# Another order of softmax pieces in TensorE's queue around the state chain of a hybrid decoder trunk

## The chip, the cores and the metric

The kernel is one program on one NeuronCore of a Trainium2 chip (five engines: TensorE or PE, VectorE or DVE, ScalarE or ACT, GpSimd or POOL, SyncE or SP, which issues most DMAs). The metric is the device time of one execution in microseconds, as the median of the runs.

## What is computed

Two layers of a decoder trunk, 256 tokens by 1024 columns, all float32. Each layer: a modulated norm, one input projection, three groups of heads side by side, one output projection, then a mixture of experts. The two groups that this change touches are the softmax heads (scores, mask, exponential, values) and the RWKV-7 heads, whose recurrence over the tokens is, cut to its core:

```python
def _rwkv7_step(state, inp):
    r_t, w_t, k_t, v_t, kk_t, a_t = inp
    sa = jnp.einsum('bhvk,bhk->bhv', state, -kk_t)
    state = (state * w_t[:, :, None, :] + sa[..., None] * (kk_t * a_t)[:, :, None, :]
             + v_t[..., None] * k_t[:, :, None, :])
    return state, jnp.einsum('bhvk,bhk->bhv', state, r_t)
...
    y = ((y - mean) * lax.rsqrt(var + GN_EPS)).reshape(B, S, RWKV_WIDTH) * ln_w + ln_b
    bonus = (jnp.sum(rh * kh * r_k, axis=-1, keepdims=True) * vh).reshape(B, S, RWKV_WIDTH)
    return ((y + bonus) * g).astype(feat.dtype)
...
        mix = jnp.concatenate([rms_norm(o_nsa, norm_nsa_out[l]), rms_norm(o_moba, norm_moba_out[l]), o_rwkv], axis=-1)
        x = x + g1 * (mix @ w_out[l])
```

## The kernel before

Every engine has a program of its own, written out by hand, and semaphores join them. TensorE's results go through eight PSUM banks in turn. `bank_plan(l)` lists for a layer every bank filling in the order in which TensorE makes it, with the engine that empties it ("a" ScalarE, "v" VectorE); a filling waits until the one eight places before it is emptied. In the middle of that list stands `mixed_steps(l)`: an order of steps (kind, number) over which TensorE, ScalarE and VectorE each loop, every engine doing its share of a step when its turn comes. So this list alone sets the order of the work on three engines.

The softmax heads are 16 units in 8 pairs. S p: TensorE makes the scores of pair p into two banks (`scores`, L1002), VectorE scales, masks and takes the maximum (L2083), ScalarE the exponentials (L1498). T p: TensorE transposes them (`scores_T`, by L711), ScalarE copies them out (L1503). O p: TensorE multiplies by the values (`values`, L1021 to L1023), VectorE weights the result and adds it in (L2091 to L2101).

The RWKV-7 heads go by chunks of 64 tokens, so four chunks. After a triangular inverse (steps x, t, w1, tw) the state goes from chunk to chunk. Step u c: TensorE makes TA times state (L1082), VectorE adds Ub into Um (L2124). Step g c, for c below 3: TensorE makes the chunk's contribution to the state (L1094, L1095), after it has waited for VectorE's u; VectorE adds the old state (L2127) and scales by the decay (L2129); the next u waits for that. I call this the state chain.

Behind the chain TensorE makes ys (L1106, the states' part of the output) and yu (L1116, L1118, the chunks' own part) in two banks each. ScalarE copies ys into yT (L1515, L1516), waits for the last softmax values and sums their squares (L1382). VectorE adds yu into yT (L2138), turns the sums of squares into mean squares (L1804), GpSimd takes the inverse root (L1648), VectorE scales the attention rows (L2141, L2143) and signals `s_o`. TensorE meanwhile makes the next layer's modulation rows (`next_rows(2)`, L756) in layer 0, and in layer 1 `unread("mT0", 2)`: two products whose result nobody reads (L790). Then come the transposes mT of the attention rows (L711), the head sums gm of yT (L892), which wait for yu, and the output products (L1149), which read eight tiles of activations: five from mT, three from the RWKV-7 rows (`s_mixT`, VectorE's L2170).

The waits that hold the chain on TensorE, in words of the code:

```python
                        if n == 0:
                            emptied(l, "ta1")
                        else:
                            pe.wait_ge(s_st, l * (NCH - 1) + n)
...
                        b = fill(l, f"g{n}s")
                        emptied(l, f"u{n}1")
```

Of the kernel before, what the change touches and what calls it, by code (L numbers as in the profile page):

```python
# [26 lines left out]
P = 128  # L27
# [75 lines left out]
def mixed_steps(l):  # L103
# [11 lines left out]
    for c in range(NCH):  # L115
        order += [("u", c)]
        if c == 0:
            order += [("S", p), ("T", p - 1)]
        elif c == 1:
            order += [("T", p), ("O", p - 1)]  # L120
        elif c == 2:
            order += [("O", p)]
        if c < NCH - 1:
            order += [("g", c)]
            if c == 0:
                order += [("O", p - 2)]
# [8 lines left out]
def step_banks(step):  # L135
# [14 lines left out]
    if kind == "u":  # L150
        return [(f"u{n}{b}", "v") for b in range(2)]
    if kind == "g":
        return [(f"g{n}s", "v")]
# [22 lines left out]
def trunk(nc, x, c, positions, w_mod, b_mod, norm_mix, norm_ffn, w_in, phi_w1, phi_w2, phi_pos,  # L176
          mu, w_up, w0, a_up, a0, g_up, k_k, k_a, r_k, ln_w, ln_b, nsa_out, moba_out, w_out,
          w_router, router_bias, moe_g, moe_u, moe_d, norm_final, table, out):
    with ExitStack() as ctx:  # L179
# [501 lines left out]
        def _(pe):  # L681
# [6 lines left out]
            def emptied(l, name):  # L688

                drained(pe, l, name)  # L690
                hold()
# [25 lines left out]
            for l in range(DEPTH):  # L717
# [294 lines left out]
                def values(p):  # L1012

                    for h in range(2):
                        u = 2 * p + h
                        _, _, _, v, _ = head_of(u)
                        b = fill(l, f"O{u}")
                        emptied(l, f"T{u}")
                        hold()
                        PTs = PT_of[p % 2][:, h]  # L1020
                        mm(b[:, 0:HD], PTs[:, 0:P], v(0), start=True, stop=True)  # L1021
                        mm(b[:, HD:2 * HD], PTs[:, P:2 * P], v(0), start=True, stop=False)
                        done(f"O{u}", mm(b[:, HD:2 * HD], PTs[:, 2 * P:3 * P], v(1), start=False, stop=True))  # L1023

                emptied(l, "qk4")
                for kind, n in mixed_steps(l):
# [8 lines left out]
                    elif kind == "O":  # L1035
                        values(n)
# [84 lines left out]
                if l == DEPTH - 1:  # L1121
                    unread("mT0", 2)
# [589 lines left out]
        def _(dve):  # L1712
# [70 lines left out]
            for l in range(DEPTH):  # L1783
# [288 lines left out]
                for kind, n in mixed_steps(l):  # L2072
# [14 lines left out]
                    elif kind == "O":  # L2087
                        for u in (2 * n, 2 * n + 1):
# [46 lines left out]
                for c2 in range(2):  # L2135
                    b = take(f"yu{c2}")
                    y4 = yT.rearrange("p i (t c s) -> p c t i s", t=TB, c=2)[:, c2]
                    free(tt(y4, b[:, 0:RW].rearrange("p (t i s) -> p t i s", t=TB, i=3), y4, ALU.add))  # L2138
                mean_square(1, 2, [(2, 4, NSA_W), (4, 6, MOBA_W)])
# [6 lines left out]
                ins.then_inc(s_o, 1)  # L2146

# [287 lines left out]
```

## Time and profile before

| what | us |
|---|---|
| median of 3 runs | 904.75 |
| runs | 899.89, 905.48, 904.75 |
| profiled execution | 898.01 |
| its span | 895.9 |
| PE busy in it | 822.0 (92%) |
| DVE busy | 649.6 (73%) |
| ACT busy | 383.2 (43%) |
| POOL busy | 66.6 (7%) |

The profile shows one execution, whose own time stands beside its span; busy shares are means over stages with different limits. "PEclk" is the share of full speed that the chip granted TensorE, 1.00 for 2.4 GHz and 0.50 for 1.2. "PEld" is TensorE's loading of weights, whose starts are a good clock for its order; a float32 product counts as two instructions in the trace and as one in the lists of order below.

### The profile page before, as it was taken

The numbers are of one execution on the slowest core, as the hardware profiler recorded it, in microseconds if no ns is written. First come the engines' busy times: TensorE is split into PE (matmuls) and PEld (weight loads), VectorE is DVE, ScalarE is ACT, GpSimd is POOL, SyncE is SP. The second block draws the span as 40 slices with busy tenths as digits, with TensorE's granted clock in tenths as the row PEclk, the third lists the DMA queues.
The fourth block names the chain that finished last, engine by engine and source line by source line (L and its number), as shares of the span: only waits on it lengthen the run. The fifth ranks groups of instructions, "written<-read, shape, count | busy, mean of one in ns | idle before, by whom it ended". The sixth has DMA issues, their size and how long they took to land. (4 is left out here: it accounts for less than half of the span.)

```text
span 895.9 us, 15915 instructions
## 1 busy us (share of the span) xinstructions
PE 822.0 (92%) x5991; PEld 614.0 (69%) x5991; DVE 649.6 (73%) x1280; ACT 383.2 (43%) x686; POOL 66.6 (7%) x75
## 2 busy tenths in 40 slices
PE   3899989999898889999989999999989899999994
PEld 0587765688753767777757876568874377787773
DVE  2367986555475798999858769865537589999974
ACT  2201201345233587787621110144523367877751
POOL 0000231310000000000000023131000100000000
PEclk9899989999899899999999999999979999999998
DMA  8999966820025289999788947720000529999951
GB/s 315 377 318 298 367 219 238 304 98 2 3 95 195 88 296 362 350 359 363 247 285 267 337 165 261 282 95 3 4 1 1 187 67 308 360 354 346 364 201 48
DMA packets 135433, 197.76 MB, mean 221 GB/s; under 512 B 14272, under 2 KB 87730, under 8 KB 135346
## 3 DMA queue, kind: packets, MB, share of 16 engines
q1 hardware_dynamic: 134194, 195.50, 63.2%
q10 hardware_dynamic: 1152, 1.05, 0.5%
q8 instruction: 61, 1.00, 0.5%
q14 instruction: 26, 0.21, 0.1%
HBM read 194.44 MB, written 1.05 MB: 218 GB/s over the span
## 5 line engine op out<-in xcount | busy, mean ns | idle before, releaser
L2183 DVE TENSOR_TENSOR gate_up_low<-weight_ring,gate_up_high 128x1024 fp32r<-128x1024 f32 x128 | 150.4, 1219 | 11.0 <-ACT gate_up_high L1533 7.4
L1533 ACT ACTIVATE gate_up_high<-weight_ring 128x1024 fp32r<-128x1024 f32 x128 | 131.3, 1056 | 57.1 <-DMA weight_ring<-in_moe_w_up_dram 43.7
L1232 PE MATMUL bank<-gate_up_high,slot_T_high 128*128 128x512 f32 x256 | 103.8, 406 | 2.6 <-DVE gate_up_low L2183 2.1
L1233 PE MATMUL bank<-gate_up_low,slot_T_high 128*128 128x512 f32 x256 | 101.0, 395 | 0.0
L1234 PE MATMUL bank<-gate_up_high,slot_T_low 128*128 128x512 f32 x256 | 100.9, 394 | 0.0
L824 PE MATMUL bank<-activations_T,weight_ring 128*128 128x256 f32 x416 | 93.3, 387 | 4.2 <-ACT activations_T L1420 2.6
L843 PE MATMUL bank<-weight_ring,activations_T 128*128 128x384 f32 (+2 forms) x256 | 95.1, 526 | 0.8 <-DMA weight_ring<-in_w_in_dram 0.8
L824 PEld LDWEIGHTS bank<-activations_T,weight_ring 128*128 128x128 f32 x416 | 80.3, 194 | 16.0 <-issue 4.4
L843 PEld LDWEIGHTS bank<-weight_ring,activations_T 128*128 128x128 f32 x256 | 48.2, 193 | 40.5 <-issue 17.1
L2183 DVE TENSOR_TENSOR down_low<-weight_ring,down_high 128x1024 fp32r<-128x1024 f32 x64 | 75.6, 1222 | 0.0
L1539 ACT ACTIVATE down_high<-weight_ring 128x1024 fp32r<-128x1024 f32 x64 | 67.7, 1057 | 14.4 <-DMA weight_ring<-in_moe_w_down_dram 14.4
L1232 PE MATMUL bank<-down_high,hidden_T_high 128*128 128x512 f32 x128 | 51.5, 403 | 7.4 <-DVE hidden_T_low L2324 7.2
L1232 PEld LDWEIGHTS bank<-gate_up_high,slot_T_high 128*128 128x128 f32 x256 | 48.1, 188 | 14.1 <-DVE gate_up_low L2183 3.0
L1234 PEld LDWEIGHTS bank<-gate_up_high,slot_T_low 128*128 128x128 f32 x256 | 48.1, 188 | 11.4
L1149 PE MATMUL bank<-weight_ring,activations_T 128*128 128x512 f32 x128 | 55.6, 592 | 0.0
L1233 PEld LDWEIGHTS bank<-gate_up_low,slot_T_high 128*128 128x128 f32 x256 | 48.2, 188 | 9.8
L1233 PE MATMUL bank<-down_low,hidden_T_high 128*128 128x512 f32 x128 | 50.4, 394 | 0.0
L1234 PE MATMUL bank<-down_high,hidden_T_low 128*128 128x512 f32 x128 | 50.2, 392 | 0.0
L1648 POOL TENSOR_TENSOR norm_stats<-norm_stats,minus_half 128x1 f32<-128x1 f32 (+2 forms) x10 | 7.6, 762 | 547.0 <-DVE norm_stats L1781 367.9
L1768 DVE SCALAR_TENSOR_TENSOR slot_T<-modulation_ring,silu_c,slot_T 128x512 f32<-128x512 f32 x56 | 42.3, 756 | 3.3 <-DMA modulation_ring<-in_w_mod_dram 1.4
L1768 DVE SCALAR_TENSOR_TENSOR modulation_acc<-modulation_ring,silu_c,modulation_acc 128x512 f32<-128x512 f32 x56 | 42.1, 752 | 2.7 <-DMA modulation_ring<-in_w_mod_dram 0.8
L1149 PEld LDWEIGHTS bank<-weight_ring,activations_T 128*128 128x128 f32 x128 | 24.2, 190 | 28.8 <-issue 28.7
(351 smaller groups left out, 1365.0 us busy)
## 6 DMA issues: line engine op xcount, KB each, us to landing
modulation_ring<-in_w_mod_dram SPq DMA_DIRECT2D x44, 1024.0 KB, 6.5
weight_ring<-in_moe_w_gate_dram SPq DMA_DIRECT2D x64, 512.0 KB, 4.8
weight_ring<-in_moe_w_up_dram SPq DMA_DIRECT2D x64, 512.0 KB, 6.0
weight_ring<-in_moe_w_down_dram SPq DMA_DIRECT2D x32, 1024.0 KB, 6.2
weight_ring<-in_w_in_dram SPq DMA_DIRECT2D x9, 2048.0 KB, 11.2
weight_ring<-in_w_out_dram SPq DMA_DIRECT2D x4, 2048.0 KB, 10.7
weight_ring<-in_w_mod_dram SPq DMA_DIRECT2D x4, 1024.0 KB, 11.8
weight_ring<-in_w_in_dram SPq DMA_DIRECT2D x2, 1608.0 KB, 10.8
```

Source lines behind the costliest of these rows:

```text
L824: last = mm(b[:, at:at + SEQ], ring[:, r, k, c0:c0 + P], actT[:, k, :], start=k == 0, stop=k == KD - 1)
L843: last = mm(b[:, 0:n], actT[:, k, t * P:(t + 1) * P], ring[:, r, k, c0:c0 + n], start=k == 0, stop=k == KD - 1)
L1149: last = mm(b[:], actT[:, k, t * P:(t + 1) * P], ring[:, 1 + half, k, :], start=k == 0, stop=k == KD - 1)
L1232: mm(out_, a_hi, b_hi, start=start, stop=False)
L1233: mm(out_, a_hi, b_lo, start=False, stop=False)
L1234: return mm(out_, a_lo, b_hi, start=False, stop=stop)
L1533: A(parts(gu_hi[j], 4 * c)[part], parts(ring[:, j], 4 * c)[part], ACT.Copy).then_inc(s_guhi[c], 1)
L1539: A(parts(dn_hi[j])[part], parts(ring[:, 2], 4 * j)[part], ACT.Copy).then_inc(s_dhi, 1)
L1648: return g.tensor_tensor(src, src, mhalf[:].to_broadcast([P, w]), ALU.pow)
L1768: ins = stt(o, w[:, k], sc, o, ALU.mult, ALU.add)
L2183: tt(lo, w, hi.bitcast(F32), ALU.subtract).then_inc(lo_sem, 1)
```

## The change

The tail of `mixed_steps` (pair number p is 7 there) is written out anew. In short, with T 6 the transposes of pair 6 and V 12, V 13 the two heads of pair 6's values:

before: u0, S7, T6, g0, O5, u1, T7, O6, g1, u2, O7, g2, u3

now: u0, S7, g0, T6, u1, O5, g1, T7, u2, V12, g2, V13, u3, O7

A step kind V is added, which does one head where O does two, on TensorE and on VectorE. VectorE's addition of the second half of yu moves from ahead of the mean squares to behind `s_o`. In layer 1 one of two dummy products ahead of mT goes.

```diff
--- before.py
+++ after.py
@@ -112,18 +112,8 @@
         p += 1
     order += [("w1", 0), ("S", p), ("T", p - 1), ("tw", 0), ("O", p - 2)]
     p += 1
-    for c in range(NCH):
-        order += [("u", c)]
-        if c == 0:
-            order += [("S", p), ("T", p - 1)]
-        elif c == 1:
-            order += [("T", p), ("O", p - 1)]
-        elif c == 2:
-            order += [("O", p)]
-        if c < NCH - 1:
-            order += [("g", c)]
-            if c == 0:
-                order += [("O", p - 2)]
+    order += [("u", 0), ("S", p), ("g", 0), ("T", p - 1), ("u", 1), ("O", p - 2), ("g", 1), ("T", p), ("u", 2)]
+    order += [("V", 2 * p - 2), ("g", 2), ("V", 2 * p - 1), ("u", 3), ("O", p)]
     assert p == PAIRED - 1
     order = [(k, n) for k, n in order if k not in "STO" or n >= 0]
     if l < DEPTH - 1:
@@ -149,6 +139,8 @@
         return [("ub0", "a"), ("ub1", "a"), ("ta0", "a"), ("ta1", "a")]
     if kind == "u":
         return [(f"u{n}{b}", "v") for b in range(2)]
+    if kind == "V":
+        return [(f"O{n}", "v")]
     if kind == "g":
         return [(f"g{n}s", "v")]
     return [(f"{kind}{2 * n + h}", "a" if kind == "T" else "v") for h in range(2)]
@@ -1009,18 +1001,16 @@
                         pe.wait_ge(s_ex, l * 16 + 2 * p + h + 1)
                         transposes(l, f"T{2 * p + h}", [(n * P, S_of[p % 2][:, h, n * P:(n + 1) * P]) for n in range(3)])
 
-                def values(p):
-
-                    for h in range(2):
-                        u = 2 * p + h
-                        _, _, _, v, _ = head_of(u)
-                        b = fill(l, f"O{u}")
-                        emptied(l, f"T{u}")
-                        hold()
-                        PTs = PT_of[p % 2][:, h]
-                        mm(b[:, 0:HD], PTs[:, 0:P], v(0), start=True, stop=True)
-                        mm(b[:, HD:2 * HD], PTs[:, P:2 * P], v(0), start=True, stop=False)
-                        done(f"O{u}", mm(b[:, HD:2 * HD], PTs[:, 2 * P:3 * P], v(1), start=False, stop=True))
+                def values(u):
+
+                    _, _, _, v, _ = head_of(u)
+                    b = fill(l, f"O{u}")
+                    emptied(l, f"T{u}")
+                    hold()
+                    PTs = PT_of[u // 2 % 2][:, u % 2]
+                    mm(b[:, 0:HD], PTs[:, 0:P], v(0), start=True, stop=True)
+                    mm(b[:, HD:2 * HD], PTs[:, P:2 * P], v(0), start=True, stop=False)
+                    done(f"O{u}", mm(b[:, HD:2 * HD], PTs[:, 2 * P:3 * P], v(1), start=False, stop=True))
 
                 emptied(l, "qk4")
                 for kind, n in mixed_steps(l):
@@ -1033,6 +1023,8 @@
                     elif kind == "T":
                         scores_T(n)
                     elif kind == "O":
+                        values(2 * n), values(2 * n + 1)
+                    elif kind == "V":
                         values(n)
                     elif kind == "x":
                         pe.wait_ge(s_mask, l * len(LEVELS) + n + 1)
@@ -1119,7 +1111,7 @@
                     done(f"yu{c2}", last)
                 next_rows(2)
                 if l == DEPTH - 1:
-                    unread("mT0", 2)
+                    unread("mT0", 1)
                 pe.wait_ge(s_o, l + 1)
                 srcs = [lambda t, i=i: onsa[:, t, i * P:(i + 1) * P] for i in range(3)] \
                     + [lambda t, i=i: omob[:, t, i * P:(i + 1) * P] for i in range(2)]
@@ -2084,8 +2076,8 @@
                                                              scale=-SCALE, scalar=3e38, op0=ALU.add, op1=ALU.min,
                                                              accum_out=amx[:, t, j:j + 1])
                             free(ins)
-                    elif kind == "O":
-                        for u in (2 * n, 2 * n + 1):
+                    elif kind in "OV":
+                        for u in (2 * n, 2 * n + 1) if kind == "O" else (n,):
                             branch, h = head_of(u)[4]
                             b = take(f"O{u}")
                             d(v.reciprocal(awt[:, u, :], asm[:, u, :]))
@@ -2132,10 +2124,13 @@
                 drained(dve, l, "O15")
                 dve.sem_inc(s_on, 1)
                 drained(dve, l, "ys1")
-                for c2 in range(2):
+                def y_sum(c2):
+
                     b = take(f"yu{c2}")
                     y4 = yT.rearrange("p i (t c s) -> p c t i s", t=TB, c=2)[:, c2]
                     free(tt(y4, b[:, 0:RW].rearrange("p (t i s) -> p t i s", t=TB, i=3), y4, ALU.add))
+
+                y_sum(0)
                 mean_square(1, 2, [(2, 4, NSA_W), (4, 6, MOBA_W)])
                 for t in range(TB):
                     d(ts(onsa[:, t], onsa[:, t], stat[:, 2 + t:3 + t], None, ALU.mult))
@@ -2144,6 +2139,7 @@
                     if t == 0:
                         d(ins)
                 ins.then_inc(s_o, 1)
+                y_sum(1)
 
                 drained(dve, l, "yu1")
                 yf, sf, rf_ = (z.rearrange("p i t -> p (i t)") for z in (yT, ysq, big[:, 5]))
```

TensorE, start of the chain in layer 0, before (line numbers are those of each kernel; in the changed one a line stands 8 to 10 lower here): L1082 is u 0, L1002 S 7, L711 T 6, L1094 the first of g 0.

```order
110 L1082 MATMUL bank<-rwkv_state,rwkv_T 64x64 x6
111 L1002 MATMUL bank<-attention_room 128x128 x2
112 L1002 MATMUL bank<-attention_room 128x256 x2
113 L711 MATMUL bank<-shape_constants,attention_room 128x128 x6
114 L1094 MATMUL bank<-rwkv_rows 64x64
```

The same place now: L1074 is u, L994 S 7, L1086 and L1087 g 0.

```order
110 L1074 MATMUL bank<-rwkv_state,rwkv_T 64x64 x6
111 L994 MATMUL bank<-attention_room 128x128 x2
112 L994 MATMUL bank<-attention_room 128x256 x2
113 L1086 MATMUL bank<-rwkv_rows 64x64
114 L1087 MATMUL bank<-rwkv_spare,rwkv_rows 64x64
```

And the end of g 0 now, with T 6 (L703) and u 1 behind it:

```order
123 L1086 MATMUL bank<-rwkv_rows 64x64
124 L1087 MATMUL bank<-rwkv_spare,rwkv_rows 64x64
125 L703 MATMUL bank<-shape_constants,attention_room 128x128 x6
126 L1074 MATMUL bank<-rwkv_state,rwkv_T 64x64 x6
127 L1011 MATMUL bank<-attention_room 128x64
```

So T 6 has moved from ahead of g 0 to behind it.

TensorE, end of the chain in layer 0, before: the last products of g 2, u 3, ys (L1106), the first of yu.

```order
169 L1094 MATMUL bank<-rwkv_rows 64x64
170 L1095 MATMUL bank<-rwkv_spare,rwkv_rows 64x64
171 L1082 MATMUL bank<-rwkv_state,rwkv_T 64x64 x6
172 L1106 MATMUL bank<-rwkv_T,rwkv_state 64x64 x24
173 L1116 MATMUL bank<-rwkv_features_T,rwkv_rows 64x64
174 L1118 MATMUL bank<-rwkv_features_T,rwkv_spare 64x64
```

Now, from the last products of g 2: V 13 (L1011 to L1013), u 3, O 7 (two heads), ys.

```order
161 L1087 MATMUL bank<-rwkv_spare,rwkv_rows 64x64
162 L1011 MATMUL bank<-attention_room 128x64
163 L1012 MATMUL bank<-attention_room 128x64
164 L1013 MATMUL bank<-attention_room 128x64
165 L1074 MATMUL bank<-rwkv_state,rwkv_T 64x64 x6
166 L1011 MATMUL bank<-attention_room 128x64
167 L1012 MATMUL bank<-attention_room 128x64
168 L1013 MATMUL bank<-attention_room 128x64
169 L1011 MATMUL bank<-attention_room 128x64
170 L1012 MATMUL bank<-attention_room 128x64
171 L1013 MATMUL bank<-attention_room 128x64
172 L1098 MATMUL bank<-rwkv_T,rwkv_state 64x64 x24
```

O 7 stood ahead of g 2 and now stands between u 3 and ys; V 13 is in the wait before u 3.

VectorE, end of the chain in layer 0, before: O 7's two heads (L2091, L2101), the state (L2127, L2129), u 3 (L2124), both halves of yu (L2138 x2), mean squares, scaling, gm.

```order
255 L2091 RECIPROCAL softmax_weight<-softmax_sum 128x2
256 L2101 TENSOR_SCALAR attention_room<-bank,softmax_weight 128x64 x2
257 L2091 RECIPROCAL softmax_weight<-softmax_sum 128x2
258 L2101 TENSOR_SCALAR attention_room<-bank,softmax_weight 128x64 x2
259 L2127 TENSOR_TENSOR state_sum<-bank,rwkv_state 128x192
260 L2129 TENSOR_TENSOR rwkv_state<-state_sum,chunk_decay 128x192
261 L2124 TENSOR_TENSOR rwkv_spare<-bank,rwkv_T 64x192 x2
262 L2138 TENSOR_TENSOR rwkv_features_T<-bank,rwkv_features_T 128x2x3x64 x2
263 L1804 TENSOR_SCALAR norm_stats<-norm_stats 128x2 x2
264 L2141 TENSOR_SCALAR attention_room<-attention_room,norm_stats 128x384 x2
265 L2143 TENSOR_SCALAR attention_room<-attention_room,norm_stats 128x256 x2
266 L2152 SCALAR_TENSOR_TENSOR rwkv_features_T<-bank,rwkv_features_T 128x512
```

And now:

```order
257 L2116 TENSOR_TENSOR rwkv_spare<-bank,rwkv_T 64x192 x2
258 L2083 RECIPROCAL softmax_weight<-softmax_sum 128x2
259 L2093 TENSOR_SCALAR attention_room<-bank,softmax_weight 128x64 x2
260 L2083 RECIPROCAL softmax_weight<-softmax_sum 128x2
261 L2093 TENSOR_SCALAR attention_room<-bank,softmax_weight 128x64 x2
262 L2131 TENSOR_TENSOR rwkv_features_T<-bank,rwkv_features_T 128x2x3x64
263 L1796 TENSOR_SCALAR norm_stats<-norm_stats 128x2 x2
264 L2136 TENSOR_SCALAR attention_room<-attention_room,norm_stats 128x384 x2
265 L2138 TENSOR_SCALAR attention_room<-attention_room,norm_stats 128x256 x2
266 L2131 TENSOR_TENSOR rwkv_features_T<-bank,rwkv_features_T 128x2x3x64
267 L2148 SCALAR_TENSOR_TENSOR rwkv_features_T<-bank,rwkv_features_T 128x512
```

O 7's heads come after u 3; of yu's two halves one stands ahead of the mean squares (L1796) and one behind the scaling (L2136, L2138).

## Rows read from the trace of the kernel before

**Rows 1.** Timeline of layer 0's chain: start us, us, engine line, tiles [idle before].
```profile
222.11 0.59 PEld L1082 LDWEIGHTS bank<-rwkv_state,rwkv_T 64*64 64x64 f32 x12 [0.36 <-issue]
...
222.76 0.52 PEld L1002 LDWEIGHTS bank<-attention_room 64*128 64x128 f32 x8
...
223.62 0.64 PEld L711 LDWEIGHTS bank<-shape_constants,attention_room 128*128 128x128 f32 x6 [0.33 <-issue]
...
224.43 0.19 PEld L1094 LDWEIGHTS bank<-rwkv_rows 64*64 64x64 f32 x2 [0.16 <-issue]
...
225.78 0.30 PEld L1021 LDWEIGHTS bank<-attention_room 128*128 128x128 f32 x2
...
227.27 0.59 PEld L1082 LDWEIGHTS bank<-rwkv_state,rwkv_T 64*64 64x64 f32 x12
...
230.02 0.19 PEld L1094 LDWEIGHTS bank<-rwkv_rows 64*64 64x64 f32 x2
...
232.35 0.59 PEld L1082 LDWEIGHTS bank<-rwkv_state,rwkv_T 64*64 64x64 f32 x12 [1.04 <-issue]
...
233.03 0.61 DVE L2124 TENSOR_TENSOR rwkv_spare<-bank,rwkv_T 64x192 f32<-64x192 f32 x2 [0.79 <-PE bank L1082]
...
238.35 0.63 DVE L2124 TENSOR_TENSOR rwkv_spare<-bank,rwkv_T 64x192 f32<-64x192 f32 x2 [1.12 <-PE bank L1082]
...
239.25 2.67 PEld L1106 LDWEIGHTS bank<-rwkv_T,rwkv_state 64*64 64x64 f32 x48 [0.92 <-issue]
```

**Rows 2.** The same of layer 1: start of the chain, of ys, of mT.
```profile
643.00 0.59 PEld L1082 LDWEIGHTS bank<-rwkv_state,rwkv_T 64*64 64x64 f32 x12 [0.36 <-issue]
...
660.94 2.67 PEld L1106 LDWEIGHTS bank<-rwkv_T,rwkv_state 64*64 64x64 f32 x48 [0.92 <-issue]
...
670.52 1.28 PE L711 MATMUL bank<-shape_constants,attention_room 128*128 128x128 f32 x10 [1.39 <-DVE attention_room L2143]
```

**Rows 3.** Stretches: length; busy PE, PEld, DVE, ACT, POOL; granted clock, DMA share, GB/s.
```profile
220.00:230.00 10.00, 9.75 (x118) 8.76 (x114) 6.60 (x33) 5.32 (x17) 0.00 (x0) 1.00 0.01 2
...
235.00:242.00 7.00, 5.30 (x82) 4.98 (x82) 1.63 (x6) 0.60 (x1) 0.00 (x0) 0.51 0.00 0
...
246.00:248.00 2.00, 0.68 (x8) 0.00 (x0) 1.28 (x4) 0.60 (x1) 0.68 (x1) 1.00 0.43 86
...
655.00:666.00 11.00, 9.30 (x150) 8.87 (x150) 2.47 (x9) 2.67 (x9) 0.00 (x0) 0.53 0.01 1
...
668.00:670.00 2.00, 1.13 (x3) 0.19 (x1) 0.90 (x3) 0.00 (x0) 1.02 (x1) 1.00 0.00 0
```

**Rows 4.** Timeline of layer 0 behind the chain.
```profile
241.30 0.60 ACT L1515 ACTIVATE rwkv_features_T<-bank 128x512 f32<-128x512 f32 x1 [11.91 <-PE bank L1106]
...
244.58 0.19 ACT L1382 ACTIVATION_READ_ACCUMULATOR attention_room<-attention_room 128x1 f32 x1
...
245.34 0.23 DVE L1804 TENSOR_SCALAR norm_stats<-norm_stats 128x2 f32<-128x2 f32 x2
...
248.13 1.28 PE L711 MATMUL bank<-shape_constants,attention_room 128*128 128x128 f32 x10 [1.45 <-DVE attention_room L2143]
```

**Rows 5.** Timeline of layer 0: dense 64 x 64 products at full clock.
```profile
218.95 1.31 PEld L1068 LDWEIGHTS bank<-rwkv_T,rwkv_rows 64*64 64x64 f32 x47
```

**Rows 6.** Timeline of layer 1: dummy products, second y_sum.
```profile
667.15 1.98 PE L790 MATMUL bank<-shape_constants 128*128 128x512 f32 x4
...
667.26 0.56 DVE L2138 TENSOR_TENSOR rwkv_features_T<-bank,rwkv_features_T 128x384 f32<-128x384 f32 x1 [0.64 <-PE bank L1118]
```

**Rows 7.** Busy time by stretch, around a full stop of TensorE.
```profile
120.00:123.00 3.00, 0.43 (x2) 0.00 (x0) 2.93 (x4) 0.00 (x0) 3.00 (x4) 0.92 1.05 388
...
122.00:130.00 8.00, 6.93 (x70) 5.42 (x71) 5.35 (x18) 0.23 (x1) 3.34 (x6) 0.57 0.31 113
```

**Rows 8.** Timeline of layer 0: output products, VectorE's last input to them.
```profile
254.51 20.76 PE L1149 MATMUL bank<-weight_ring,activations_T 128*128 128x512 f32 x48
...
264.28 0.96 DVE L2170 TENSOR_TENSOR activations_T<-rwkv_features_T,rwkv_T 128x768 f32<-128x768 f32 x1
```

## The prediction

> **What bounds the kernel now.** Read the granted clock and TensorE's busy time first, then the order of time around the state chain. TensorE is the engine that is hardly ever free, and one that waits for a short answer of another engine stands in the path. The chain is such a place: TensorE computes u (chunk c), VectorE adds it into Um, TensorE computes g, VectorE folds it into the state, and only then can the next u start. Whatever stands in TensorE's queue between two of these steps is free as long as it is shorter than the answer, and is paid in full beyond that. In layer 0 the chain takes from 222.11 to 239.25, 17.14 us from u 0 to the first product of ys [rows 1]; in layer 1 from 643.00 to 660.94, 17.94 us [rows 2].
>
> What each piece costs TensorE, from one start to the next in [rows 1]: u 0.65 us (222.11 to 222.76), a pair of scores S 0.86 (to 223.62), a pair of transposes T 0.81 (to 224.43), g 1.35 (to 225.78), the value products of a pair (O) 1.49 (to 227.27), so about 0.75 for one head. What the answers cost: from u to when TensorE can go on, 0.68 until VectorE starts (232.35 to 233.03) + 0.61 of work + 0.27 for the handoff (VectorE's 0.63 from 238.35 ends at 238.98, TensorE goes on at 239.25) = 1.56. From g to the next u, 2.33 (230.02 to 232.35, with nothing put in between).
>
> **The second thing in these rows is the clock.** It falls inside the chain, in both layers: 1.00 granted from 220 to 230, but 0.51 from 235 to 242 and 0.53 from 655 to 666 [rows 3], so there TensorE runs at 1.2 instead of 2.4 GHz, for some 7 and 10 us. So the end of g 2, u 3, ys and a part of yu run slow. TensorE had stood 1.04 us before u 2 [rows 1].
>
> **The change, part by part.** (1) The new order of the chain. No product is added or taken away; T 6 moves behind g 0, O 5 behind u 1, T 7 behind g 1, the two heads of O 6 part (one behind u 2, one behind g 2), O 7 goes behind u 3. Each step is now the longer of the answer and of TensorE's own pieces, with full clock:
> u 0 to g 0: max(1.56; 0.65 + 0.86) = 1.56 (before 2.32).
> g 0 to u 1: max(2.33; 1.35 + 0.81) = 2.33.
> u 1 to g 1: 0.65 + 1.49 = 2.14, since O 5 is a pair and longer than the answer.
> g 1 to u 2: max(2.33; 2.16) = 2.33.
> u 2 to g 2: max(1.56; 1.40) = 1.56.
> g 2 to u 3: max(2.33; 2.10) = 2.33.
> u 3 to ys: 0.65 + 1.49 = 2.14.
> Sum 14.39 us. That is 2.75 less than layer 0's 17.14 and 3.55 less than layer 1's 17.94. Part of it is the slow clock that g 2 and u 3 have now; if the clock is kept, it goes.
>
> Queues behind the moved pieces: VectorE has the drain of S 7 (four passes, some 1.3 us) between u 0 and g 0's sum. It starts when S is filled, near 223.9 in the old timing, and ends near 225.1; g 0 is filled near the same time (it would start at 223.67 and takes 1.35). So it is hidden, with nothing to spare; 0.3 us each layer is what it may cost. ScalarE's copy of T 6 still stands behind the exponentials of pair 7, but its reader, the first head of O 6, comes over 4 us later. The drains of the single heads on VectorE are 0.65 us each and lie between two answers; O 7's drains end near 237.2, before ScalarE asks for the attention rows. SP's queue has no transfer that waits on one of these steps; GpSimd's only wait behind them is the norm, below. I count these at nothing, since each lies inside an answer that is longer.
>
> (2) Behind the chain. The 48 instructions of ys take 2.67 us now at the low clock [rows 1] and the same number of the same 64 x 64 shape 1.31 to 1.34 at full clock (47 in 1.31, [rows 5]). The next that ends last is not TensorE but ScalarE: it copies ys, then squares the attention rows, from 241.30 to 244.77 (244.58 + 0.19); mean_square follows on VectorE at 245.34, after y_sum of both halves, then GpSimd, VectorE's scaling, and the transposes mT at 248.13 [rows 4]. From the start of ys to mT that is 8.88 us in layer 0 and, from 660.94 to 670.52, 9.58 in layer 1 [rows 2]. With full clock and y_sum(1) taken out of the way: ys filled and ScalarE started after 1.20 (two thirds of 1.4, plus the same 0.27), its copies and squares 3.25 (3.47 less its 0.26 wait between the two copies, rounded), 0.08 of handoff, and 2.79 from the norm to mT (245.34 to 248.13) = 7.32. So 1.56 less in layer 0 and 2.26 in layer 1. About 0.5 and 1.1 of these are y_sum(1), which now follows the scaling: in layer 1 it starts at 667.26, after VectorE has waited 0.64 for yu, and takes 0.56 [rows 6]. Its new place costs nothing: its reader is the head sum gm, after 1.1 us of transposes.
>
> (3) One dummy product less before mT in layer 1. The two take 1.98 us from 667.15 and leave TensorE idle for 1.39 before 670.52; the clock stays at 1.00 [rows 2, 3, 6]. Now the dummy ends near 1.0 us after yu and TensorE idles about 2 us. Its own time is off the path. Its price is the clock, which the trace doesn't show for this place. The nearest low stretch behind a full stop of this kind is that at 122: TensorE was busy 0.43 of 3 us, and the next 8 have 0.57 granted, some 7 us at 1.2 GHz [rows 7]. Behind mT such a stretch would slow the head sums and the first output products, which run at 0.43 us each (20.76 us for 48, [rows 8]); 7 us at half speed lose 3.4. So 0 to 3.4 us; I take 1.2, nearer to nothing, as the stop at 670 and that at 246 to 248 (0.68 of 2.00 busy, clock 1.00) [rows 3] kept the clock.
>
> Does a gain here reach the end? Yes: the output products start as soon as TensorE gets there, run back to back for over 20 us, and what their later rows need, VectorE's row at 264.28, is done some 6 us before they come to it [rows 8]. The weights are then loaded on signals of these products, so the expert stage moves as a whole.
>
> **The sum.** 2.75 + 1.56 in layer 0, 3.55 + 2.26 in layer 1: 10.1 us; less 1.2 for the dummy: 8.9. The profiled execution took 898.01 us around its span of 895.9, 0.7% under the median of 904.75; I carry the difference over to the median: 895.8 us. A measurement of this kernel tells about 1%, 9.0 us, from no change, so the forecast lies on that line.
>
> **Rivals.** (a) The clock still falls in a chain. For it: the filler is thin (products of 64 columns, transposes), and the fall came where there was filler on one side. Against: in the new order the stops left are 0.05, 0.17, 0.17, 0.16 and 0.23 us by the sums above, where now there is one of about 1 us before u 2 and, in the same way, others before u 3 and ys. Then u 3, O 7 and ys run slow: O 7 at half speed costs 1.5 more, u 3 0.35, ys 1.3. One layer: gain about 7, 897.8. Both: gain about 3.5, 901.2.
> The Trainium skill ("TensorE: Matmul & The Clock Gate", section "A second HAM failure mode: psum-queue depth-cycling") speaks for this rival: a TensorE that stops briefly and often between groups of products swings between its two clocks. By that rule both chains would fall and the time would be (a)'s second figure; by the row of 220 to 230, where TensorE is busy 9.75 of 10 us with the same kinds of pieces in turn and keeps 1.00 [rows 3], it would be the forecast.
>
> (b) The single dummy costs its full 3.4 us and nothing else goes wrong: 898.0. With no cost at all: 894.6.
>
> (c) The gain is eaten behind the chain: a transfer or a low stretch after the router lands worse, by as much as was won. The expert stage is near a balance of TensorE, VectorE and DMA, so an early start could just wait for weights. Against it: their loads are issued on the same signals. Gain 0 to 3: 903.
>
> (d) Slower than before: the clock falls at the start of the chain, before g 0, and stays low for all of it. The pieces then take twice their time: (0.65 x 4 + 0.86 + 0.81 x 2 + 1.35 x 3 + 1.49 x 3) = 13.6, so up to 27.2 less the overlap with answers, some 24 us for 17.1. That is 6.5 us lost per layer, less 0.5 to 1.1 for y_sum: in both layers about 11, 916. It decides when the fall comes before u 1; from 222 to 230 nothing in the order up to g 0 gets thinner, so it is unlikely.
>
> **Chances.** Forecast (chains keep the clock, dummy between its bounds) 0.60; (a) in one layer 0.15, in both 0.09; (c) 0.11; (d) 0.05. (b) lies inside the first. Range 891 to 901.5: below, the whole 10.1 with one of the other low stretches of 7 us gone; above, (a) in both. Faster by over 1%: two thirds of the first case, 0.40, and a little of (a): 0.42. Slower by over 1%: 0.04. Within: 0.54.
>
> **What would show it.** In the changed profile: u 0 to ys 14.4 us in both layers; g 0 right behind S 7; no low clock between u 0 and the end of yu; ys in 1.4; mT 21.7 after u 0; y_sum(1) behind the scaling; TensorE idle about 2 us before mT of layer 1, and its clock behind that. Wrong it would be if the clock is low in the chain, or if VectorE starts the state sum late because of S 7's or a head's drain.

## The result and the profile after

| | before | after |
|---|---|---|
| median of the timed executions | 903.29 us (899.89 to 905.48, 4) | 889.38 us (887.37 to 889.88, 4) |
| profiled execution | 898.01, span 895.9 | 887.37, span 885.3 |
| mean granted clock of the profiled execution | 0.970 | 0.981 |

The ratio is 0.9858 with an interval of 0.9823 to 0.9894: 13.9 us or 1.4% faster. The forecast was 895.8 us in 891.0 to 901.5. The direction is right, but the gain is 5 us larger than the 8.9 that the sum gave, and the time lies 1.6 us below the range. Of the 6.4 us between forecast and result 1.5 are chance: the median of the kernel before was 904.75 when the forecast was made and is 903.29 with one more execution.

The page of the changed kernel, busy time of the engines and the granted clock in 40 slices of 22 us:

```profile
PE 817.5 (92%) x5989; PEld 608.2 (69%) x5989; DVE 649.9 (73%) x1280; ACT 383.5 (43%) x686; POOL 66.7 (8%) x75
...
PEclk9899999999999899999999999999999899999998
```

The chains lie in the 10th and 11th and in the 29th and 30th slice, and the clock reads 9 in all four.

**Layer 0's chain**, the changed kernel's timeline (start us, us, engine line, tiles, idle before), beside [rows 1]:

```profile
219.81 0.59 PEld L1074 LDWEIGHTS bank<-rwkv_state,rwkv_T 64*64 64x64 f32 x12 [0.36 <-issue]
...
220.47 0.52 PEld L994 LDWEIGHTS bank<-attention_room 64*128 64x128 f32 x8
...
221.32 0.19 PEld L1086 LDWEIGHTS bank<-rwkv_rows 64*64 64x64 f32 x2 [0.33 <-issue]
...
222.68 0.65 PEld L703 LDWEIGHTS bank<-shape_constants,attention_room 128*128 128x128 f32 x6
...
222.79 0.36 DVE L2119 TENSOR_TENSOR state_sum<-bank,rwkv_state 128x192 f32<-128x192 f32 x1
...
223.66 0.59 PEld L1074 LDWEIGHTS bank<-rwkv_state,rwkv_T 64*64 64x64 f32 x12 [0.33 <-issue]
...
228.13 0.59 PEld L1074 LDWEIGHTS bank<-rwkv_state,rwkv_T 64*64 64x64 f32 x12 [0.34 <-issue]
...
231.94 0.59 PEld L1074 LDWEIGHTS bank<-rwkv_state,rwkv_T 64*64 64x64 f32 x12 [0.23 <-issue]
...
234.08 1.48 PEld L1098 LDWEIGHTS bank<-rwkv_T,rwkv_state 64*64 64x64 f32 x48
...
238.19 0.19 ACT L1374 ACTIVATION_READ_ACCUMULATOR attention_room<-attention_room 128x1 f32 x1
...
238.45 0.24 DVE L1796 TENSOR_SCALAR norm_stats<-norm_stats 128x2 f32<-128x2 f32 x2 [0.65 <-ACTq L1511]
...
241.26 1.28 PE L703 MATMUL bank<-shape_constants,attention_room 128*128 128x128 f32 x10 [0.99 <-DVE attention_room L2138]
```

From u 0 to ys are 14.27 us (219.81 to 234.08), where before it took 17.14 [rows 1]; no stop ahead of a u is over 0.36, where before there was one of 1.04 ahead of u 2. (A stop is here the idle time of the weight loads, the number in brackets.) g 0 is filled near 222.67 (221.32 + 1.35), and VectorE starts its sum at 222.79, with no idle time of its own ahead of it: the drain of S 7 ends just in time, and u 1 comes 2.34 us behind g 0, where the forecast said 2.33. ys takes 1.48 instead of 2.67, and from ys to mT it is 7.15.

**Layer 1**, start of u 0, of ys, the dummy product, mT, to be read beside [rows 2, 6]:

```profile
638.07 0.59 PEld L1074 LDWEIGHTS bank<-rwkv_state,rwkv_T 64*64 64x64 f32 x12 [0.36 <-issue]
...
652.35 1.48 PEld L1098 LDWEIGHTS bank<-rwkv_T,rwkv_state 64*64 64x64 f32 x48
...
656.92 1.12 PE L782 MATMUL bank<-shape_constants 128*128 128x512 f32 x2
...
659.49 1.07 PEld L703 LDWEIGHTS bank<-shape_constants,attention_room 128*128 128x128 f32 x10 [2.28 <-issue]
659.52 1.28 PE L703 MATMUL bank<-shape_constants,attention_room 128*128 128x128 f32 x10 [1.48 <-DVE attention_room L2138]
```

**Both chains and the place behind mT of layer 0** (columns as in [rows 3]):

```profile
219.00:241.00 22.00, 20.64 (x342) 17.43 (x340) 13.23 (x57) 7.61 (x25) 1.03 (x1) 1.00 0.03 6
246.00:251.00 5.00, 5.00 (x12) 2.59 (x12) 3.58 (x4) 0.00 (x0) 0.00 (x0) 0.66 0.11 38
638.00:660.00 22.00, 20.03 (x327) 17.62 (x328) 13.15 (x55) 6.49 (x22) 1.03 (x1) 1.00 0.01 3
```

The clock is whole in both chains. The two spans differ by 10.6 us, and the stretches of the chains up to mT differ by as much. From u 0 to mT, each taken by its weight loads:

| u 0 to mT, us | profile of before | forecast | profile after |
|---|---|---|---|
| layer 0 | 25.99 | 21.7 | 21.42 |
| layer 1 | 27.49 | 21.7 | 21.42 |

That is 4.57 + 6.07 = 10.64 us. So between the two profiled executions the sum was right, and yet the medians are 13.9 us apart. That, and what of the gain belongs to the clock, is what the experiments are about.

### The profile page after: what moved, and what is told of

It is laid out like the page before. It is cut to its first block and busy times, and to the rows that moved or that the text cites. A ratio compares the mean times of both kernels' runs of the same rounds, so it can differ in the third digit from the quotient of the medians.

```text
span 885.3 us, 15911 instructions
## 1 busy us (share of the span) xinstructions
PE 817.5 (92%) x5989; PEld 608.2 (69%) x5989; DVE 649.9 (73%) x1280; ACT 383.5 (43%) x686; POOL 66.7 (8%) x75
## 5 line engine op out<-in xcount | busy, mean ns | idle before, releaser
L2179 DVE TENSOR_TENSOR gate_up_low<-weight_ring,gate_up_high 128x1024 fp32r<-128x1024 f32 x128 | 150.3, 1218 | 10.6 <-ACT gate_up_high L1525 7.0
## 6 DMA issues: line engine op xcount, KB each, us to landing
weight_ring<-in_w_in_dram SPq DMA_DIRECT2D x2, 1608.0 KB, 10.8
```

Of the source, the lines that this page charges most:

```text
L2179: tt(lo, w, hi.bitcast(F32), ALU.subtract).then_inc(lo_sem, 1)
```

## The experiments

In the texts of expectation, the changed kernel is the one whose result stands above. Each experiment has the runs of the kernel before on its own chip beside it.

**1. The new order alone.** The changed order of the chain with both y_sum halves ahead of the mean squares and two dummy products, as before:

```diff
-    for c in range(NCH):
-        order += [("u", c)]
...
+    order += [("u", 0), ("S", p), ("g", 0), ("T", p - 1), ("u", 1), ("O", p - 2), ("g", 1), ("T", p), ("u", 2)]
+    order += [("V", 2 * p - 2), ("g", 2), ("V", 2 * p - 1), ("u", 3), ("O", p)]
```

> The new order of the chain alone: both halves of yu are added ahead of the mean squares again, and both dummy products stand before mT in layer 1. My theory (waits filled, and the clock kept because of it, local gains as summed): u 0 to ys 14.3 us in both layers, clock 1.00 from u 0 to the end of yu, u 0 to mT about 22.0 instead of 21.4, so 9 to 10 us under before in the profile and 12 to 13 us in the median. Rival (the dummy or the moved sum did part of what the median won over the forecast): the median gains 9 or less here.

Measured: 890.9 us (888.5 to 893.4, 6 executions) against 903.2 (23): 0.9871, 0.9836 to 0.9906. From u 0 to ys 14.27 and 14.28, to mT 21.89 and 22.46, which is 0.47 and 1.04 more than in the changed kernel: the price of y_sum(1)'s old place, forecast as 0.5 and 1.1. The order brings 12 of the 14 us by itself. One expectation missed: this profile (891.29 us) is 6.7 us shorter than that of before and not 9 to 10. The chains are 9.1 us shorter, but outside them TensorE ran at 1.2 GHz for 41.2 us here and for 35.3 before.

**2. The old order with its clock kept.** The rival that the shorter waits count, and not the clock, is taken apart by filling the waits with products that nobody reads, ahead of u 2, u 3 and ys:

```diff
-                def unread(name, n):
+                def unread(name, n, w=512):
...
+                        if n >= 2:
+                            unread(f"u{n}0", 1, 384)
...
+                unread("ys0", 1, 384)
```

> The kernel before in its own order, with one dummy product of 384 columns (some 0.65 us, result unread) in the wait before u 2, before u 3 and before ys, in both layers; they fit in these waits of about 1 us. If the clock falls in the chain because of these stops (my theory), it is kept here: u 0 to ys 16.3 us instead of 17.1 and 17.9, ys in 1.4, and u 0 to mT some 2 us shorter in layer 0 and 3 in layer 1, together 4 to 6 us under before. If the clock has another cause, it falls near where it fell, and the time is that of before within 1 us, or slower by what the dummies don't fit in.

Measured: 892.45 us (889.62 to 894.16, 6) against 903.2: 0.9887, 0.9852 to 0.9922. The stretches of both chains:

```profile
220.00:245.00 25.00, 23.09 (x350) 18.50 (x350) 13.86 (x58) 7.69 (x25) 1.03 (x1) 1.00 0.06 14
641.00:666.00 25.00, 23.16 (x338) 18.78 (x338) 13.86 (x58) 7.20 (x24) 1.02 (x1) 1.00 0.01 2
```

A dummy product in layer 0's wait, and the u 2 that follows it:

```profile
230.14 0.91 PE L790 MATMUL bank<-shape_constants 128*128 128x384 f32 x2
231.12 0.59 PEld L1084 LDWEIGHTS bank<-rwkv_state,rwkv_T 64*64 64x64 f32 x12 [0.68 <-issue]
```

From u 0 to ys 16.3 us, as expected, and to mT 23.9 in both layers, 2.1 and 3.6 less than in the profile of before: 5.7 us. But the median fell by 10.8 (7.0 to 13.4 by the interval). The clock alone brings about three quarters of the change's gain, and, by the medians, nearly twice what the profile of before leaves room for. So the low clock of that profile was not typical of its kernel. The rest, 3.1 us by the medians, is what the order, y_sum and the dummy bring at full clock; by the profiles it is 892.74 less 887.37, 5.4 us, of which 4.96 lie between u 0 and mT.

**3. y_sum(1) behind the scaling, alone**, in the old order:

```diff
-                for c2 in range(2):
+                def y_sum(c2):
...
+                y_sum(0)
...
+                y_sum(1)
```

> The kernel before with the second half of yu added behind the scaling, nothing else. By the rows 0.5 us in layer 0 and 1.1 in layer 1, together 1.6 us; the chain and its clock as before. If the median gains over 3 us, the sum was mis-sized here.

Measured: 901.08 us (896.25 to 904.52, 12) against 903.2: 0.9977, 0.9952 to 1.0002. The point is 2.1 us and the interval just reaches no change; the prediction's 0.5 + 1.1 lies inside. Its profile gave what was to count for more:

```profile
233.00:250.00 17.00, 15.30 (x201) 11.82 (x201) 4.91 (x17) 3.12 (x10) 1.03 (x1) 0.51 0.05 7
660.00:677.00 17.00, 15.30 (x189) 12.63 (x189) 4.62 (x17) 3.12 (x10) 1.02 (x1) 0.50 0.01 2
```

With the old order the clock was low for 17 us in each layer, from the chain to mT, in this execution (904.5 us), not for 7 and 10 as in [rows 3].

**4. One dummy product instead of two, alone**, in the old order:

```diff
-                    unread("mT0", 2)
+                    unread("mT0", 1)
```

> The kernel before with one dummy product less before mT in layer 1, nothing else. If the dummy guards the clock: a low stretch behind mT in layer 1 in some executions, 0 to 3.4 us slower. If it guards nothing: the time of before, and the products' own time off the path. A gain over 1 us would be against both.

Measured: 904.36 us (899.25 to 908.92, 12) against 903.2: 1.0017, 0.9991 to 1.0044. There is no gain, and a price is neither shown by the median nor excluded: the interval reaches 4.0 us. Four of the twelve executions (906.73 to 908.92 us, clock 0.955 to 0.958) are longer than the longest of the 56 of the kernel before on record beside the experiments, 905.66. So in some executions the second dummy does seem to be worth something. The profiled one, of 899.39 us, shows no low clock behind mT of layer 1. It shows something else, at u 2, u 3 and ys of layer 0:

```profile
229.78 0.59 PEld L1082 LDWEIGHTS bank<-rwkv_state,rwkv_T 64*64 64x64 f32 x12 [1.04 <-issue]
...
234.25 0.59 PEld L1082 LDWEIGHTS bank<-rwkv_state,rwkv_T 64*64 64x64 f32 x12 [1.04 <-issue]
...
235.82 2.37 PEld L1106 LDWEIGHTS bank<-rwkv_T,rwkv_state 64*64 64x64 f32 x48 [0.98 <-issue]
```

```profile
219.00:236.00 17.00, 14.02 (x184) 12.62 (x185) 11.04 (x49) 3.75 (x13) 0.00 (x0) 1.00 0.01 2
```

Here the clock stayed whole through two stops of 1.04 us and fell only behind the third. A stop of about 1 us does not lower the clock every time.

**5 and 6. The changed kernel with two dummies, and with none.** What the one that is left is worth where mT now stands:

```diff
-                    unread("mT0", 1)
+                    unread("mT0", 2)
```

> The changed kernel with both dummy products before mT in layer 1, as before. If the single dummy let the clock fall behind mT in some executions (the forecast's price, 0 to 3.4 us), this one is faster than the changed kernel by up to 3.4 us, most likely 1. If dummies guard nothing at this place, it is the same as the changed kernel, 889.4, within 1 us: they end before the attention rows are ready.

```diff
-                if l == DEPTH - 1:
-                    unread("mT0", 1)
```

> The changed kernel without any dummy product before mT. TensorE then stands about 3 us there. If a stop of this length costs the clock, a low stretch follows mT in most executions and the time is 1 to 3 us over the changed kernel's 889.4. If not, the same within 1 us.

Measured against 901.6 us (11): with two 888.02 (883.15 to 890.64, 5), 0.9854, 0.983 to 0.9879; with none 889.25 (886.35 to 889.4, 4), 0.9862, 0.9836 to 0.9888. Neither can be told from the changed kernel's 0.9858. Without a dummy the profile does show the price that was feared. TensorE's clock falls within its stop of 2.26 us ahead of mT of layer 1 and stays low behind it:

```profile
657.00:661.00 4.00, 3.42 (x12) 2.87 (x13) 0.90 (x3) 2.26 (x6) 0.00 (x0) 0.57 0.00 0
```

but 4 us at 0.57 lose 1.7 us at most, and that is within what these medians can tell apart.

**7. One stop put back.** The changed kernel with O 6 as a pair ahead of g 2 again, so that nothing stands between g 2 and u 3:

```diff
-    order += [("V", 2 * p - 2), ("g", 2), ("V", 2 * p - 1), ("u", 3), ("O", p)]
+    order += [("O", p - 1), ("g", 2), ("u", 3), ("O", p)]
```

> The changed kernel, but with the values of pair 6 as a pair in the wait before g 2, and nothing in the wait before u 3. By the durations: u 2 to g 2 0.65 + 1.49 = 2.14 instead of 1.56 (1.45 was measured for the 0.81 of T there), so 0.6 us longer per layer, 1.2 us in all, if the clock is kept. If the empty wait of about 1 us before u 3 alone is enough to lose the clock, ys and yu run slow and it costs 3 us per layer or more: 895 and over.

Measured: 893.26 us (889.61 to 899.33, 6) against 901.6: 0.9907, 0.9873 to 0.994. The timeline at u 3 and ys of layer 0, and the stretches:

```profile
233.12 0.59 PEld L1074 LDWEIGHTS bank<-rwkv_state,rwkv_T 64*64 64x64 f32 x12 [1.04 <-issue]
...
236.50 2.64 PEld L1098 LDWEIGHTS bank<-rwkv_T,rwkv_state 64*64 64x64 f32 x48
```

```profile
220.00:233.00 13.00, 11.70 (x153) 10.29 (x152) 8.93 (x40) 3.53 (x13) 0.00 (x0) 1.00 0.01 2
233.00:240.00 7.00, 6.85 (x89) 6.70 (x91) 1.92 (x8) 1.22 (x3) 0.00 (x0) 0.56 0.01 2
653.00:660.00 7.00, 6.07 (x66) 5.72 (x65) 2.63 (x10) 0.00 (x0) 0.00 (x0) 0.55 0.01 2
```

A single stop of 1.04 us is back, and with it the fall, in both layers: some 0.7 us behind the end of the stop in layer 0 (233 to 234 still has 0.92) and within it in layer 1 (653 to 654 has 0.84). TensorE is then busy 6.85 of 7 us in layer 0 and still granted only 0.56. The stretch up to mT grows to 24.53 and 24.87 us, by 6.6 us together. Of these 0.7 us a layer is the longer step itself (u 2 to u 3 4.48 instead of 3.81), the rest the clock. The median did not reach the 895 that was expected for a clock lost each time, and the executions spread widely. The shortest, 889.61 us at a mean clock of 0.978, is as short as one of the changed kernel.

**8. The squares sooner.** ScalarE's squares of the first three tiles of attention rows ahead of its copy of ys, and both y_sum halves behind the scaling:

```diff
+                act.wait_ge(s_on0, l + 1)
+                square_sum(a, [(onsa[:, t, :], NSA_W) for t in range(TB)], 2)
...
-                square_sum(a, [(onsa[:, t, :], NSA_W) for t in range(TB)] + [(omob[:, t, :], MOBA_W) for t in range(TB)], 2)
+                square_sum(a, [(omob[:, t, :], MOBA_W) for t in range(TB)], 4)
...
+                        if n == 1:
+                            d.sync()
+                            drained(dve, l, "O11")
+                            dve.sem_inc(s_on0, 1)
```

> The changed kernel, with ScalarE squaring the attention rows of the first group as soon as pair 5's values are in, before ys, and both halves of yu added behind the scaling. What ends last behind the chain is ScalarE's copies and squares; two of its four squares (1.2 us) move into time in which it waits. If ScalarE is that bound, mT comes 1.2 us earlier in each layer, u 0 to mT 20.2 instead of 21.4, and the time 2 to 2.5 us under the changed kernel. If something else is next at once (the last values on VectorE), less than 0.5.

Measured: 887.0 us (883.01 to 890.46, 6) against 901.6: 0.9835, 0.9806 to 0.9864. Layer 1 took 20.25 us from u 0 to mT, as expected with 20.2, layer 0 23.45, since there the clock fell inside the chain:

```profile
231.00:238.00 7.00, 6.88 (x79) 6.54 (x79) 2.98 (x13) 0.60 (x1) 0.00 (x0) 0.55 0.01 2
639.00:660.00 21.00, 20.14 (x327) 17.51 (x327) 12.88 (x56) 6.67 (x23) 1.02 (x1) 1.00 0.01 3
```

This is the same order of the chain, with the same short stops. In the profiles the new order makes the fall rare; it does not exclude it.

**9. The kernel before, once more**, unchanged, for a second profile of it:

> The kernel before, unchanged, for one more profile of it. The forecast was carried from one profiled execution of 898.01 us with a granted clock of 0.970, while most executions of the kernel before have 0.96 and 902 to 905 us. If the missing 4 to 5 us lie in longer low stretches of the state chain, an execution near 904 shows some 17 us at 1.2 GHz around the chain in each layer, where the first profile has 7 and 10. If they lie elsewhere, its chain stretches are as in the first profile.

Measured: 901.84 us (898.79 to 905.43, 8) against 901.4 (22): 0.9996, 0.9973 to 1.002. The profiled execution took 904.34 us, with a mean clock of 0.957. Its page, its stretches, and its timeline at u 2, u 3, ys and mT of layer 0:

```profile
span 902.3 us, 15915 instructions
...
PEclk9899999999599899999999999999969899999997
```

```profile
229.00:250.00 21.00, 18.44 (x220) 14.86 (x220) 6.46 (x22) 3.12 (x10) 1.03 (x1) 0.52 0.03 5
660.00:677.00 17.00, 15.30 (x188) 12.65 (x187) 4.33 (x14) 3.21 (x11) 1.02 (x1) 0.50 0.00 1
```

```profile
229.82 0.88 PEld L1082 LDWEIGHTS bank<-rwkv_state,rwkv_T 64*64 64x64 f32 x12 [1.04 <-issue]
...
236.93 0.99 PEld L1082 LDWEIGHTS bank<-rwkv_state,rwkv_T 64*64 64x64 f32 x12 [1.09 <-issue]
...
238.84 2.67 PEld L1106 LDWEIGHTS bank<-rwkv_T,rwkv_state 64*64 64x64 f32 x48 [0.92 <-issue]
...
250.03 1.26 PEld L711 LDWEIGHTS bank<-shape_constants,attention_room 128*128 128x128 f32 x10 [1.66 <-issue]
```

The same program, 6.3 us longer, and 5.3 of these lie between u 0 and mT: 30.45 and 28.31 us, where the first profile had 25.99 and 27.49. In layer 0 the clock falls at the end of the stop ahead of u 2, where in the first profile it fell 2.7 us behind it (232.35 to 235), and it stays low until mT, so everything behind u 2 is slow. In layer 1 it falls 2.5 us behind the start of u 2 (657.52 to 660), not far from the 1.8 of the first profile (653.25 to 655), but lasts 17 us instead of 10. Against this execution the changed kernel's profile is 17.0 us shorter, 15.9 of them in the chains (58.76 to 42.84).

The four profiles of the old order with empty waits, side by side:

| kernel | profiled execution, us | u 0 to mT, layers 0 and 1, us | together | us at 1.2 GHz in these low stretches | elsewhere |
|---|---|---|---|---|---|
| before | 898.01 | 25.99, 27.49 | 53.48 | 17.0 | 35.3 |
| experiment 4 | 899.39 | 25.45, 27.47 | 52.92 | 13.6 | 39.6 |
| experiment 9 (before again) | 904.34 | 30.45, 28.31 | 58.76 | 37.6 | 40.5 |
| experiment 3 | 904.50 | 28.84, 28.00 | 56.84 | 34.2 | 37.1 |

(Microseconds at 1.2 GHz are summed over stretches of 1 us.) The short executions are those with short low stretches in the chains; what lies elsewhere does not divide them.

Beside the experiments the kernel before was executed 56 times, with a median of 902.3 us. The times go with the clock that each execution was granted: 16 with a mean clock of 0.960 or less have a median of 904.5 us, 15 with 0.968 or more one of 899.9. Only 3 of the 56 are shorter than the 898.01 from which the forecast was made. The 904.34 of this second profile is longer than the median, so a typical execution lies between the two profiles.

**10. One stop filled.** Of experiment 2's dummies only the one ahead of u 2:

```diff
+                        if n == 2:
+                            unread(f"u{n}0", 1, 384)
```

> The kernel before with a single dummy product of 384 columns, in the wait before u 2, in both layers; the waits before u 3 and before ys stay empty. If the first stop alone starts the fall, this is as good as three dummies, 892 to 893. If any of the three stops is enough, it stays near before, 899 to 903, and the low stretch starts later, near u 3.

Measured: 897.71 us (891.82 to 900.96, 11) against 901.4: 0.9943, 0.9922 to 0.9964. That is between its two expectations. Its profile is of 891.82 us, so again its shortest execution. The timeline at u 3 and ys of layer 0, and the stretches:

```profile
233.66 0.67 PEld L1084 LDWEIGHTS bank<-rwkv_state,rwkv_T 64*64 64x64 f32 x12 [1.04 <-issue]
...
235.23 2.67 PEld L1108 LDWEIGHTS bank<-rwkv_T,rwkv_state 64*64 64x64 f32 x48 [0.90 <-issue]
```

```profile
219.00:234.00 15.00, 13.97 (x172) 12.24 (x174) 9.85 (x44) 3.48 (x12) 0.00 (x0) 1.00 0.01 3
234.00:238.00 4.00, 3.21 (x61) 3.10 (x61) 0.64 (x2) 0.60 (x1) 0.00 (x0) 0.60 0.00 0
654.00:658.00 4.00, 3.13 (x61) 3.02 (x58) 0.64 (x2) 0.60 (x1) 0.00 (x0) 0.57 0.00 0
```

The fall comes later, some 1.1 us behind the next stop of 1.04 us and within the one ahead of ys. So filling the first stop alone is not enough. Together with experiment 7, where one stop left ahead of u 3 brought the fall back, this says that every stop of about 1 us in the chain should go. A stop left ahead of u 2 alone, or of ys alone, was not tried.

**11. Experiment 8 with two dummy products** ahead of layer 1's mT:

```diff
-                    unread("mT0", 1)
+                    unread("mT0", 2)
```

> The changed kernel with early squares and both halves of yu behind the scaling, and both dummy products before mT in layer 1. If the two small gains add up (2.4 us for the squares, 0 to 1.4 for the second dummy): 885.5 to 887. If the dummy is worth nothing: that of early squares alone, 887.

Measured: 885.78 us (884.13 to 889.98, 5) against 901.4: 0.9828, 0.9797 to 0.9859. It has the lowest time of all, but its interval overlaps that of the changed kernel, so a gain over it is likely and not shown.

## Why the prediction was wrong

**The step that failed** is the last of the sum: "I carry the difference over to the median". It treated the profiled execution's low clock, "for some 7 and 10 us", as the kernel's. That execution was the shortest that had been shown, 898.01 us against a median of 904.75, and its low stretches were short, as the table of experiment 9 shows. Where the clock stays low until mT, as in experiments 3 and 9, it is 17 to 21 us in each layer. Against experiment 9's profile the change takes 15.9 us out between u 0 and mT, against experiment 3's 14.0 (56.84 to 42.84, with y_sum(1) already moved), against the first one's 10.6. The term "3.55 + 2.26" and "2.75 + 1.56", 10.1, was right for one execution (10.64 measured) and about 4 us short for the median: 13.9. The two go together so: 10.6 us between the profiles, plus the 5.3 by which the profile of before lies under its median (898.01 to 903.29), less the 2.0 by which the changed kernel's does (887.37 to 889.38). Experiment 2 shows it apart from the rest: the clock alone brought 10.8 us by the medians. The profile of before had 5.7 to give, experiment 9's has 10.96 (58.76 to 47.80). The warning stood in the numbers: an execution 0.7% under the median, in a kernel whose profile shows a stretch at half clock. The range failed with it: its lower end allowed "the whole 10.1 with one of the other low stretches of 7 us gone", and had no case for longer stretches in the chains themselves. That the time fell just out of the range, and not just in, is partly chance: the measured ratio times the old median of 904.75 would be 891.9.

**The dummy's 1.2** is a term that the runs neither show nor exclude. In the new order two, one and none give 0.9854, 0.9858 and 0.9862, steps of 0.4 us where each interval reaches 2 to 3 us to either side. In the old order one less moved the median by 1.2 us, within an interval of -0.8 to 4.0, and four executions became longer than any of before (experiment 4). The changed kernel's profile has none of the price. TensorE's stop ahead of mT was 1.48 us, not some 2, and the clock stayed at 1.00 behind it. A low stretch came behind mT of layer 0 instead, 246 to 251 at 0.66, where the prediction expected none: 5 us at 0.66 lose 1.7 us. It lies behind mT and is not in the 10.64 us. Summed over stretches of 1 us, TensorE ran at 1.2 GHz for 33.6 us outside the chains after and for 35.3 before, so elsewhere about as much went as came here.

**The steps of the chain** held. "u 0 to ys 14.4 us in both layers": 14.27 and 14.28. "g 0 right behind S 7": 221.32, 0.85 behind S 7's start, as its 0.86 said. "No low clock between u 0 and the end of yu": 1.00 in both. "ys in 1.4": 1.48. From ys to mT 7.32 was forecast and 7.15 and 7.14 measured; mT "21.7 after u 0": 21.42. S 7's drain, "hidden, with nothing to spare", for which up to 0.3 us was allowed, cost nothing. y_sum(1)'s 0.5 + 1.1 is what separates the chains of experiment 1 from the changed kernel's (0.47 and 1.04), and inside what experiment 3 measured. One detail was off: the stops that are left ahead of u are 0.23 to 0.34 us and not 0.05 to 0.23, without harm to the time or, here, to the clock. That the gain reaches the end held too: 10.6 us in the chains, 10.6 in the spans.

**The rivals.** (c), the gain eaten behind the chain, and (d), slower, are out: the whole difference of the chains is found in the spans. (a), the clock still falls in a chain, is out as the usual case, since the profiles of the changed kernel, of the order alone, of both variants of the dummies and of experiment 11 keep it in both chains. But it does happen: in layer 0 of experiment 8's profile the clock fell in the same order, for 7 us. It is one of the twelve chains in six profiles of this order, which is too few to tell how often. Four of the six are moreover the shortest execution of their kernel, so in the longer ones a fall may be more frequent; no profile shows that.

The rule of the Trainium skill that spoke for (a) ("TensorE: Matmul & The Clock Gate", section "A second HAM failure mode: psum-queue depth-cycling"), short and frequent stops make TensorE's clock swing, describes the kernel before well: stops of 0.92 to 1.09 us between groups of products, and a clock that falls at one of them or up to 2.7 us behind it, though not at each (experiment 4). It did not hold for the stops of 0.2 to 0.4 us that the new order leaves, apart from that one fall. Stops between 0.4 and 0.9 us inside the chain no run here tried.

What stays open is what sets, from one execution to the next, when behind a stop the clock falls and for how long. From u 0 to u 2 the two profiles of before have the same steps and the same 1.04 us stop, so the chain's own steps do not decide it. Behind the chain, ahead of mT of layer 1 in the changed kernel, a stop of 1.48 us cost no clock at all.

## What to carry to other kernels

Where a profile shows a stretch at half clock and its execution is shorter than the median, the stretch may well be longer in the typical execution: compare the profiled execution's mean clock with that of others, price the stretch from a second profile, or let the range reach to a stretch that lasts until the next full wait. In a chain of short answers fill every wait until no stop of about 1 us is left, since filling only the first moves the fall to a later one. A product that nobody reads does most of it (10.8 of the 13.9 us here by the medians, 7.0 to 13.4 by the interval), and moved work does the rest.

## What the hardware showed unexpectedly

- The clock can fall at a stop of only 1.04 us, with TensorE busy 11.70 of the 13 us that end with it (experiment 7), and it does not come back with the work: at 6.85 busy of 7 us it is still 0.56. In experiment 9 TensorE is busy through every microsecond from 239 to 250 and is granted half clock in all of them:

```profile
239.00:250.00 11.00, 11.00 (x160) 7.94 (x160) 2.54 (x8) 3.12 (x10) 1.03 (x1) 0.50 0.06 8
```

- It does not fall at every such stop: in experiment 4 it stayed at 1.00 through two of 1.04 us.
- The same kernel on the same data has low stretches of 7 and 10 us in one execution and of 21 and 17 in another; 56 executions lie between 896.6 and 905.7 us, and the mean granted clock of 0.974 to 0.958 goes with them.
- A 384-column product that nobody reads ahead of each wait of the chain takes 0.91 us and keeps the clock at 1.00 over the whole 25 us, at no cost to the chain's steps: from u 2 to u 3 it is 4.47 us with it (experiment 2) and 4.47 without, where the clock was whole as well (experiment 4, layer 0).
